# Gate/up weights of a routed expert FFN in 4 MB transfers from the 44th chunk on

**Profile.** The page is one execution under the profiler, slowest core; times in us unless marked ns, Lnnn a source line. Parts: engine busy times, 40 slices in busy tenths (PEclk is TensorE's granted clock), DMA queues, the critical chain, the costliest instruction groups (busy, mean ns, idle before and its releaser), DMA issues.

```text
span 1126.6 us, 12882 instructions
## 1 busy us (share of the span) xinstructions
PE 1071.1 (95%) x5420; PEld 486.9 (43%) x5421; DVE 341.2 (30%) x606; ACT 193.1 (17%) x322; POOL 24.9 (2%) x57
## 2 busy tenths in 40 slices
PE   8999999999999999999999999999999999999995
PEld 6898998533333333333333333333333323333332
DVE  5566654322222222222222222222222221122223
ACT  6533543201111011000000000000000000000002
POOL 6200000000000000000000000000000000000000
PEclk9999999999999999999999999999999999999999
DMA  9966548799999999999999999999999999999994
GB/s 351 356 219 208 177 183 347 288 429 426 428 427 429 428 428 427 428 428 428 427 427 428 427 429 427 428 428 429 427 428 427 427 427 428 428 429 427 427 427 163
DMA packets 52151, 437.94 MB, mean 389 GB/s; under 512 B 5328, under 2 KB 23168, under 8 KB 27520
## 3 DMA queue, kind: packets, MB, share of 16 engines
q1 hardware_dynamic: 52000, 437.10, 93.5%
q10 hardware_dynamic: 96, 0.02, 0.0%
HBM read 435.47 MB, written 1.05 MB: 387 GB/s over the span
## 4 chain that ended last, share of the span: by engine, by line
PE 62%; DMA 25%; DVE 9%; ACT 2%; issue 1%; DVEq 0%; POOL 0%; POOLq 0%; ACTq 0%
PE ps L754 27%; DMA slot<-in_w_gate_up 25%; PE ps L788 15%; PE ps L495 6%; PE ps L552 5%; PE ps L799 3%; PE ps L772 2%; DVE lin L1363 2%; DVE glu L1366 2%; DVE glu L1359 2%; DVE lin L1360 1%; ACT sig L843 1%; PE ps L518 1%; PE ps L743 1%; PE ps L472 1%
## 5 line engine op out<-in xcount | busy, mean ns | idle before, releaser
L754 PE MATMUL ps<-slot,xT 128*64 128x512 f32 x2048 | 456.9, 595 | 17.1 <-DMA slot<-in_w_gate_up 16.2
L754 PEld LDWEIGHTS ps<-slot,xT 128*64 128x64 f32 x2048 | 142.0, 136 | 310.3 <-issue 266.4
L788 PE MATMUL ps<-slot,sig 128*64 128x512 f32 x1024 | 226.8, 595 | 6.5 <-ACT sig L843 6.5
L1372 DVE TENSOR_TENSOR n_rows<-ps,n_rows 128x1024 f32<-128x1024 f32 x62 | 73.0, 1220 | 355.5 <-PE ps L799 355.5
L788 PEld LDWEIGHTS ps<-slot,sig 128*64 128x64 f32 x1024 | 70.7, 137 | 140.6 <-issue 127.9
L1011 ACT ACTIVATE sig<-glu 128x512 f32<-128x512 f32 x32 | 20.2, 630 | 546.2 <-DVE glu L1359 546.2
L1359 DVE TENSOR_SCALAR glu<-ps 128x512 f32<-128x512 f32 x32 | 22.1, 692 | 275.9 <-PE ps L754 275.9
L1109 DVE TENSOR_TENSOR w_lo<-ring,w_hi 128x1024 fp32r<-128x1024 f32 x56 | 68.5, 1232 | 62.5 <-ACT w_hi L843 61.4
L843 ACT ACTIVATE xg_sb<-ps 128x512 f32<-128x512 f32 x65 | 38.8, 597 | 243.2 <-PE ps L788 230.0
L843 ACT ACTIVATE w_hi<-ring 128x1024 fp32r<-128x1024 f32 x56 | 58.6, 1060 | 59.2 <-PE ps L495 32.1
L799 PE MATMUL ps<-xg_sb,g_sb 64*128 64x512 f32 x256 | 63.6, 615 | 0.7 <-ACT xg_sb L843 0.7
(11 more groups left out here) (194 smaller groups left out, 701.2 us busy)
## 6 DMA issues: line engine op xcount, KB each, us to landing
slot<-in_w_gate_up SPq DMA_DIRECT2D x128, 2048.0 KB, 36.3
slot<-in_w_down SPq DMA_DIRECT2D x64, 2048.0 KB, 37.3
ring<-in_w_in SPq DMA_DIRECT2D x8, 1024.0 KB, 13.1
ring<-in_w_out SPq DMA_DIRECT2D x4, 1024.0 KB, 11.9
ring<-in_w_k SPq DMA_DIRECT2D x4, 1024.0 KB, 5.5
ring<-in_w_q SPq DMA_DIRECT2D x4, 1024.0 KB, 5.8
ring<-in_w_o SPq DMA_DIRECT2D x4, 1024.0 KB, 5.0
ring<-in_w_v SPq DMA_DIRECT2D x3, 1024.0 KB, 11.9
```

Source lines behind the costliest of these rows:

```text
L754: mm = pe.matmul(ps[CAP * half:CAP * (half + 1), bank, :], lhsT, w[:, a * CHUNK + bank * D + half * HALF:a * CHUNK + bank * D + (half + 1) ...
L788: mm = pe.matmul(ps[CAP * half:CAP * (half + 1), bank_y, :], lhsT, w[:, r * D + half * HALF:r * D + (half + 1) * HALF], start=False, stop= ...
L1372: dve.tensor_tensor(acc[:, t, :].rearrange("p (a n) -> p a n", a=2), ps[:, b:b + 2, :], before[:, t, :].rearrange("p (a n) -> p a n", a=2) ...
```

**Starting point.**

| what | value |
| --- | --- |
| time, median of 3 runs | 1128.85 us (1128.48 to 1129.29) |
| profiled execution's own time | 1128.38 us |
| its span in the trace | 1126.6 us |
| PE busy | 1071.1 us (95%) |
| DVE busy | 341.2 us (30%) |
| ACT busy | 193.1 us (17%) |
| DMA, whole span | 437.94 MB, mean 389 GB/s, 52151 packets |
| gate/up chunks | 128 transfers of 2048 KB, 36.3 us from issue to landing (median) |
| down chunks | 64 transfers of 2048 KB, 37.3 us |
| granted TensorE clock, mean | 0.998 of full speed |

**Task.**

```python
def routed_experts(hn, w_router, b_router, w_gate_up, b_gate_up, w_down, b_down):
    xt = hn.reshape(t, d)                                  # (256, 1024)
    logits = xt @ w_router + b_router
    top_val, top_idx = lax.top_k(logits, TOP_K)            # 4 of 32
    gates = jax.nn.softmax(top_val, axis=-1)
    ...
    def block_step(acc, blk):
        tok, g, e = blk
        xb = xt[tok]
        gu = xb @ w_gate_up[e] + b_gate_up[e]              # w_gate_up[e]: 1024 x 2048, 8 MB
        x_glu = jnp.minimum(gu[:, :D_FF], SWIGLU_LIMIT)
        x_lin = jnp.clip(gu[:, D_FF:], -SWIGLU_LIMIT, SWIGLU_LIMIT)
        act = (x_lin + 1) * (x_glu * jax.nn.sigmoid(SWIGLU_ALPHA * x_glu))
        y = act @ w_down[e] + b_down[e]                    # w_down[e]: 1024 x 1024, 4 MB
        acc = acc.at[tok].add(y * g[:, None])
        return acc, None
```

**Patch.** From chunk 44 (expert 7, chunk 2) up to the last expert, which is left out, two neighbouring gate/up chunks are read in one transfer of 4 MB, a run of 32 KB in each partition, into two slots that lie side by side. Down chunks and the six chunks of the last expert stay single. From chunk 44 on the ring is five pairs of slots, ten slots; the eleventh (at 128 KB) is left to the gain of the final norm, whose load now follows right behind the last chunk's. A transfer waits until both chunks that lay in its slots are used, and both new chunks are ready when the whole transfer has landed. Slots are numbered anew (`UNIT_SLOTS`) and the tenth slot keeps its place while the eleventh and the bias change theirs in SBUF. The first eleven loads go to the same slots in the same order, but carry other chunks: in the order of loading 9, 4, 0, 1, 10, 5, 2, 7, 3, 8, 6 where they were 0 to 10.

```diff
@@ -58,8 +58,38 @@
 FRONT = 7 * 4
 
 
-SLOT_ORDER = (10, 4, 2, 3, 8, 5, 0, 7, 1, 9, 6)
-RING = len(SLOT_ORDER)
+LOAD_ORDER = (10, 4, 2, 3, 8, 5, 0, 7, 1, 9, 6)
+UNIT_SLOTS = (2, 3, 0, 1, 4, 5, 6, 7, 9, 10, 8)
+RING = len(UNIT_SLOTS)
+PAIRED_FROM, PAIRED_TO = 4 * RING, TOTAL - PER_EXPERT
+PAIRS = RING // 2
+
+
+def ring_plan():
+
+
+    last, count, transfers, slot_of, full = {}, [0] * RING, [], [], []
+    n = pair = 0
+    while n < TOTAL:
+        if n < PAIRED_FROM:
+            into = [UNIT_SLOTS[n % RING]]
+        else:
+            into = list(UNIT_SLOTS[2 * (pair % PAIRS):2 * (pair % PAIRS) + 2])
+            pair += 1
+        wide = PAIRED_FROM <= n < PAIRED_TO and (False or n % PER_EXPERT < GATE_UP)
+        for group in ([into] if wide else [[i] for i in into]):
+            first_used = max(last.get(i, -1) for i in group) + 1
+            count[group[0]] += 1
+            transfers.append((n, group, first_used))
+            for i in group:
+                last[i] = n
+                slot_of.append(i)
+                full.append((group[0], count[group[0]]))
+                n += 1
+    return transfers, slot_of, full, count
+
+
+TRANSFERS, SLOT_OF, FULL, SLOT_COUNT = ring_plan()
 HI_BUFS, LO_BUFS = 4, 4
 R_ORDER = {"w_v": (0, 1, 2, 3), "w_out": (0, 1, 2, 3), "w_o": (0, 2, 1, 3)}
 
@@ -108,7 +138,10 @@
             return nc.alloc_sbuf_tensor_at(name, shape, dt, offset=base + 4 * (int(kb * KB) + skip))
 
         ring = at("ring", 0, [P, FRONT_RING, CHUNK])
-        slots = [at(f"slot{i}", kb, [P, BIG]) for i, kb in enumerate((0, 16, 32, 48, 64, 80, 96, 112, 128, 176, 198))]
+        pair_slots = {i: at(f"pair{i}", kb, [P, 2 * BIG]) for i, kb in ((0, 0), (2, 32), (4, 64), (6, 96), (9, 176))}
+        single_slot = at("single", 128, [P, BIG])
+        slots = [single_slot[:] if i == 8 else pair_slots[i][:, 0:BIG] if i in pair_slots else pair_slots[i - 1][:, BIG:2 * BIG]
+                 for i in range(RING)]
 
         mn_hi, mn_lo = at("mn_hi", 64, [P, KC, SEQ], F32R), at("mn_lo", 72, [P, KC, SEQ], F32R)
         squares_out = at("squares_out", 88, [P, TC, D])
@@ -143,7 +176,7 @@
         sel = at("sel", 173, [P, TC, CAP])
         selg = [at(f"selg{i}", 173.5 + i, [P, TC, 2, CAP]) for i in range(2)]
         onehot = [at(f"onehot{i}", 175.5 + 0.125 * i, [PARTS * E, CAP], BF16) for i in range(2)]
-        bias = at("bias", 192, [PARTS * E, 3 * D], BF16)
+        bias = at("bias", 208, [PARTS * E, 3 * D], BF16)
         h_squares = at("h_squares", 0, [P, TC, D])
 
         ident = sb("ident", [P, P])
@@ -257,8 +290,9 @@
 
         def expert_chunk(eng, n):
 
-            eng.wait_ge(big_full[n % RING], 16 * (n // RING + 1))
-            return slots[SLOT_ORDER[n % RING]][:]
+            slot, count = FULL[n]
+            eng.wait_ge(big_full[slot], 16 * count)
+            return slots[SLOT_OF[n]][:]
 
 
         others = [n for n in A_USES if n[0] not in "uCvBkql"]
@@ -285,16 +319,16 @@
                 eng.wait_ge(halves_used, 2 * (first[use] + 4))
             return R_ORDER[use][i]
 
-        def expert_source(e, c):
+        def expert_source(e, c, wide=1):
 
             if c < GATE_UP:
                 rows_of = w_gate_up[0, bass.ds(e, 1), HALF * (c // 2):HALF * (c // 2 + 1), :].rearrange("o (p a) n -> p (o a) n", a=4)
-                return rows_of[:, 2 * (c % 2):2 * (c % 2 + 1), :].rearrange("p a n -> p (a n)")
+                return rows_of[:, 2 * (c % 2):2 * (c % 2 + wide), :].rearrange("p a n -> p (a n)")
             half = w_down[0, bass.ds(e, 1), HALF * (c - GATE_UP):HALF * (c - GATE_UP + 1), :]
             return half.rearrange("o (p r) n -> p (o r n)", r=4)
 
-        GFIN_AFTER = max(n for n in range(TOTAL) if n % RING == RING - 2)
-        gfin = at("gfin", {9: 176}[SLOT_ORDER[RING - 2]], [P, D])
+        gfin = at("gfin", 128, [P, D])
+        assert UNIT_SLOTS[-1] == 8
 
         def load_most(eng):
 
@@ -317,6 +351,9 @@
 
         @block.sync
         def _(sp):
+            def load_unit(n):
+                sp.dma_start(slots[SLOT_OF[n]][:], expert_source(n // PER_EXPERT, n % PER_EXPERT)).then_inc(big_full[SLOT_OF[n]], 16)
+
             for c in range(TC):
                 sp.dma_start(mem_rows[:, c, :], mem[0, P * c:P * (c + 1), :]).then_inc(mem_in[c], 16)
             for q, (_, src) in enumerate(front):
@@ -331,7 +368,7 @@
                     sp.dma_start(gain_moe[:].rearrange("p (c a) -> p c a", c=2), g_moe[0].rearrange("(c p a) -> p c a", c=2, a=4)).then_inc(gain_in, 16)
                     sp.dma_start(bias_raw[:, 0:HALF], b_gate_up[0].rearrange("e (q n) -> (e q) n", q=4)).then_inc(raw_in, 16)
                     sp.dma_start(bias_raw[:, HALF:], b_down[0].rearrange("e (q n) -> (e q) n", q=4)).then_inc(raw_in, 16)
-                    sp.dma_start(slots[SLOT_ORDER[0]][:], expert_source(0, 0)).then_inc(big_full[0], 16)
+                    load_unit(UNIT_SLOTS.index(LOAD_ORDER[0]))
                 if q >= FRONT_RING:
                     sp.wait_ge(w_lo_ok, 2 * (q - FRONT_RING + 1))
                 if q == first["w_q"]:
@@ -348,8 +385,7 @@
                     dst, src = dst[:, 1:2, :], src[:, 1:2, :]
                 sp.dma_start(dst, src).then_inc(slot_full[q % FRONT_RING], 16)
 
-            for n in range(1, RING):
-                slot = SLOT_ORDER[n]
+            for slot in LOAD_ORDER[1:]:
                 if slot < 4:
                     last = max(q for q in range(FRONT) if q % FRONT_RING == 2 * slot + 1)
                     sp.wait_ge(w_lo_ok, 2 * (last + 1))
@@ -366,20 +402,24 @@
                     sp.wait_ge(halves_used, 2 * FRONT)
                 elif slot == 6:
                     sp.wait_ge(lg_full, TC)
-                sp.dma_start(slots[slot][:], expert_source(n // PER_EXPERT, n % PER_EXPERT)).then_inc(big_full[n], 16)
+                load_unit(UNIT_SLOTS.index(slot))
 
             most = load_most(sp)
-            for n in range(RING, TOTAL):
-                sp.wait_ge(chunks_used, n - RING + 1)
-                sp.dma_start(slots[SLOT_ORDER[n % RING]][:], expert_source(n // PER_EXPERT, n % PER_EXPERT)) \
-                    .then_inc(big_full[n % RING], 16)
-            sp.wait_ge(chunks_used, GFIN_AFTER + 1)
-            sp.dma_start(gfin[:], g_final.partition_broadcast(P)).then_inc(gfin_in, 16)
+            for n, into, used_up in TRANSFERS:
+                if n >= RING:
+                    sp.wait_ge(chunks_used, used_up)
+                    if len(into) == 1:
+                        load_unit(n)
+                    else:
+                        sp.dma_start(pair_slots[into[0]][:], expert_source(n // PER_EXPERT, n % PER_EXPERT, wide=2)) \
+                            .then_inc(big_full[into[0]], 16)
+                if n == TOTAL - 1:
+                    sp.dma_start(gfin[:], g_final.partition_broadcast(P)).then_inc(gfin_in, 16)
 
             def load_again(b, e, k):
                 sp.wait_ge(chunks_used, k * PER_EXPERT + TOTAL)
                 for c in range(PER_EXPERT):
-                    sp.dma_start(slots[SLOT_ORDER[c]][:], expert_source(e, c)).then_inc(big_full[c], 16)
+                    sp.dma_start(slots[UNIT_SLOTS[c]][:], expert_source(e, c)).then_inc(big_full[UNIT_SLOTS[c]], 16)
             more_rounds(sp, most, load_again)
             for c in range(TC):
                 for half in range(2):
```

More of the change, by code:

```diff
@@ L825, in ring_chunk @@
                 def ring_chunk(c):
-                    pe.wait_ge(big_full[c], k * 16 + 16 * (len(range(c, TOTAL, RING)) + 1))
-                    return slots[SLOT_ORDER[c]][:]
+                    pe.wait_ge(big_full[UNIT_SLOTS[c]], k * 16 + 16 * (SLOT_COUNT[UNIT_SLOTS[c]] + 1))
+                    return slots[UNIT_SLOTS[c]][:]
                 gather(s + 1)
```

**Forecast.** The prediction took the stream of expert weights through full DMA engines as the bound. From 1128.85 us it took off 2.4 for fewer packets and added 1.6 for TensorE's lag at the end: 1128.05, predicted as 1128.0 us, range 1125.0 to 1131.2.

**Effect.** The kernel needs nearly the same time, 0.18% less.

The changed kernel takes 1126.96 us (median of 20 runs, 1126.41 to 1128.43), the kernel before on the same chips 1128.91 us (20 runs). The ratio is 0.9982, 95% interval 0.9976 to 0.9989: 1.95 us less, a small gain that is clear of noise.

What follows compares the result with a forecast made beforehand.

Steps and rivals of the forecast that it cites:

- What bounds the kernel: Where the change acts, the stream of expert weights binds: DMA engines full from 350 us on, at 428 GB/s.
- No gap in the stream: At 340 to 420 us a 21.3 us lead shrinks to some 10 us, later grows to 49.0 us; no gap expected.
- The rate: Experts 7 to 30: 47 paired transfers save 20 to 80 ns each, 0.9 to 3.8 us in all, likeliest 2.4.
- The tail: Last expert: TensorE brings a 3.65 us lag with 1.24 us to make good; up to 2.4 us added, 1.6 taken.
- The sum: Whole kernel: 1128.85 - 2.4 + 1.6 = 1128.05 us.
- within 0.2%: Whole kernel: time changes by no more than 0.2% either way, chance 0.58.

**Why the prediction was nearly right, and where it was off.**

**Main cause.** In this kernel the DMA stream sets the time, and a 32 KB packet costs each DMA engine some 9 ns less than two of 16 KB. The change makes one 32 KB packet of two of 16 KB in 94 of 192 chunks. With 16 fewer data packets and 2 fewer small ones per engine and expert, an expert's 12 MB take 29.22 us where they took 29.37. Over the 23.5 experts with pairs that is 0.15 x 23.5 = 3.5 us; with the pairs of the last expert but one taken apart, where nothing is given back, 3.60 us for 45 pairs were measured, so some 3.8 us for 47. With the same 4 MB transfers but 16 KB runs an expert takes 29.35 us, and the kernel 1130.79 us; from its first expert chunk to its last scatter it takes 3.46 us more than with 32 KB runs, and 3.46 us over 47 x 8 packets per engine are the 9 ns. About 1.7 us of the gain are given back at the end, because TensorE can start on neither half of a pair before both have landed, and 1.95 us remain. That the 9 ns are a fixed cost of each packet is the plainest reading. The records of single packets point the same way: from 400 to 880 us a 16 KB packet takes 616 ns in the mean, before and with 4 MB transfers of 16 KB runs alike, and a 32 KB packet 1218 ns. Whether the order in which the two runs of a partition are read plays a part is not shown.

**What bounds the kernel** (the DMA stream, from long before TensorE first waits for it): right. The engines are full at 350 to 500 us in both kernels (DMA share 1.01), and the rate went from 428 to 430 GB/s.

**No gap in the stream** (the lead of 21.3 us bears pairs and one slot fewer): right. The DMA share of the changed kernel is 1.01 at 350 to 500 us and at 900 to 1000 us, though the time from issue to landing fell from 49.0 to 41.2 us. With pairs of slots but single transfers the kernel took 1128.93 us, the same as before, so the slot that fell out costs nothing.

**The rate** (the 47 pairs save 0.9 to 3.8 us in all, likeliest 2.4): right in kind, too small in size. It was 3.5 to 3.8 us, 75 to 80 ns a pair where I took 50, at the upper end of the range. I reasoned from the small packets, of which the rows showed 16 per transfer, and named a packet for each second run only as "perhaps". But the data packets bring most of it: taking the small packets away alone brought 0.02 us per expert, the data packets 0.13 us. The data packets could be counted beforehand: 8218 less 911 are 7307 packets for 57 transfers, about 128 each, one per partition and so one per 16 KB run. What no row told was whether 32 KB would be one packet too. The Trainium skill, "DMA: Bandwidth & Descriptors", section "Why small descriptors are slow (HBM only)", states a fixed overhead of about 3 cycles per packet, which by the 850 MHz of the same page is an estimated 3.5 ns. The runs agree that fewer packets cost less at the same bytes, but the difference is some 9 ns a packet here, by the measurement above.

**The tail** (TensorE carries the delay of its last pair into the last expert, at most 2.4 us, taken as 1.6): right, at 1.7 us, but with one term wrong. TensorE's slack was taken as the 1.24 us that it waits for chunk 3. It is 1.76 us, as an expert without waits for weights takes it 27.61 us and the weights 29.37; part of it lies in shorter waits ahead of chunk 3. One chunk's time of 3.49 us less 1.76 is 1.7 us. In the changed kernel the second pair of expert 30, the last with pairs, is taken up at 1068.03 us. Six single chunks later, at 29.37 us per expert, the last chunk of gate/up could be taken up at 1097.4 us, but TensorE, which starts on chunk 1 at 1092.20 us, reaches it at 1099.12 us, 1.7 us late. With both pairs of expert 30 taken apart the last scatter came 1.60 us earlier, which is the lag less the saving of two pairs. That only the very last pair makes the lag, as I expected after the result, was false: with it alone taken apart the kernel gained 0.5 us.

**The sum** (-2.4 + 1.6, 1128.05 us) came out 1.1 us above the measured 1126.96. The step that missed is the size of the rate term: it was taken at 50 ns a pair and measured 75 to 80 ns, nearly all from data packets. The tail was 0.1 us larger than taken and hid a little of that. With the measured terms, -3.8 + 1.7 = -2.1, the sum comes close to the measured gain of 1.95 us. That the time would stay within 0.2% held by a small margin, at 0.18%, and the interval (0.9976 to 0.9989) reaches beyond it.

**What to carry to other kernels.**

Where DMA engines are full, count packets and not transfers: runs that are contiguous over twice the length in HBM and in SBUF saved some 9 ns a packet here, even from 16 to 32 KB, while larger transfers with 16 KB runs on the SBUF side saved next to nothing (0.02 us of 29.37). A larger transfer also makes its first half as late as its second. In a steady stream that is hidden, but the consumer carries its lag into the end, so the last stages have to be fed in small pieces early enough for its slack to make the lag good: here the slack is 1.76 us per expert against the 3.49 us of one chunk by which a pair holds TensorE back, so two experts and not one. Count both effects, since the second (1.7 us) took back half of the first (3.5 to 3.8 us).

**What the runs showed of the hardware.**

- A 32 KB run per partition is recorded as one packet: 128 data packets for 4 MB. Against two packets of 16 KB it saves each engine some 9 ns (3.46 us over 376 packets), 1.5% of the 0.61 us that a 16 KB packet takes (4.9 us for 8 of them).
- The small packets at the end of a transfer are much cheaper than the 50 ns a pair that I assumed: two fewer per engine and expert moved the distance between experts by 0.02 us, 10 ns each, no more than it varies by.
- The granted clock fell to 0.50 between 204 and 206 us in both profiled executions of the changed kernel, while PE was busy throughout, and moved the first expert by 1.4 us. It did so also with 16 KB runs and with expert 30 taken apart, but not with the last pair alone taken apart, nor with single transfers, although both do the same work up to there as the changed kernel; the row of the kernel with single transfers in the windows view:

```profile
204.00:206.00 2.00, 2.00 (x20) 1.88 (x18) 0.91 (x10) 0.91 (x3) 0.00 (x0) 1.00 0.91 270
```

  So it does not hang on the change. The times of the kernel before suggest that it is struck too: of 33 executions 24 took 1128.3 to 1129.2 us at a mean granted clock of 0.997 to 0.998, and nine 1129.6 us or more, eight of these at 0.995 to 0.996. What decides it stays open. Traces of two kernels that differ by some 0.1% can only be compared from a common starting point behind such a stretch.
